# A two-layer decoder trunk: three small loads on another queue, a reordered last quarter and a split last tile

**Profile.** One profiled execution on the slowest core, in us unless ns is written; L12 is line 12 of the kernel. 1 busy time (PEld: TensorE's weight loads), 2 busy tenths in 40 slices (PEclk: granted clock), 3 DMA queues, 4 the chain that ended last, 5 costly groups with the idle time before them and its releaser, 6 DMA issues.

```text
span 960.6 us, 12967 instructions
## 1 busy us (share of the span) xinstructions
PE 947.7 (99%) x5123; PEld 810.6 (84%) x5123; DVE 683.1 (71%) x970; ACT 460.0 (48%) x587; POOL 82.5 (9%) x65
## 2 busy tenths in 40 slices
PE   8999999999999999999999999999999999999998
PEld 7878998998898898788888888888888888888877
DVE  5776766666666678977777787667666676667675
ACT  6644334334333437586666675444434434433432
POOL 1100000100000000122222220000000000010010
PEclk9999999999999999999999999999999999999999
DMA  7428682485457534143223223225676358238544
GB/s 253 128 88 232 133 248 88 89 242 152 123 114 203 157 63 132 45 115 91 76 80 90 90 79 108 89 88 132 175 219 175 104 119 260 88 89 227 167 99 121
DMA packets 99212, 128.94 MB, mean 134 GB/s; under 512 B 3201, under 2 KB 61618, under 8 KB 99162
## 3 DMA queue, kind: packets, MB, share of 16 engines
q1 hardware_dynamic: 85072, 98.31, 31.2%
q0 software_dynamic: 13984, 29.91, 16.9%
q10 hardware_dynamic: 106, 0.03, 0.0%
HBM read 126.11 MB, written 4.74 MB: 136 GB/s over the span
## 4 chain that ended last, share of the span: by engine, by line
PE 87%; DVE 7%; ACT 4%; issue 2%; DVEq 0%; ACTq 0%
PE bank L1479 27%; PE bank L1481 27%; PE bank L1480 26%; DVE w_low L960 2%; PE bank L1701 2%; PE bank L1711 2%; ACT w_high L660 1%; PE bank L1626 1%; PE bank L1737 1%; ACT w_high L597 1%; DVE h_low_buf L969 1%; ACT work L789 0%; DVE work L1360 0%; ACT h_high_buf L618 0%; ACT a_high_buf L618 0%
## 5 line engine op out<-in xcount | busy, mean ns | idle before, releaser
L1479 PE MATMUL bank<-h_high_buf,w_high 128*128 128x512 f32 x640 | 252.4, 394 | 0.7 <-DVE w_low L960 0.7
L1481 PE MATMUL bank<-h_high_buf,w_low 128*128 128x512 f32 x640 | 249.4, 390 | 0.0
L1480 PE MATMUL bank<-h_low_buf,w_high 128*128 128x512 f32 x640 | 249.2, 389 | 0.0
L960 DVE TENSOR_TENSOR w_low<-raw,w_high 128x2048 fp32r<-128x2048 f32 (+1 forms) x66 | 143.8, 2178 | 69.1 <-ACT w_high L660 48.9
L1479 PE MATMUL bank<-a_high_buf,w_high 128*128 128x256 f32 (+1 forms) x592 | 184.5, 312 | 1.4 <-DVE a_low_buf L969 0.7
L1481 PE MATMUL bank<-a_high_buf,w_low 128*128 128x256 f32 (+1 forms) x592 | 182.9, 309 | 0.0
L1480 PE MATMUL bank<-a_low_buf,w_high 128*128 128x256 f32 (+1 forms) x592 | 182.8, 309 | 0.0
L1479 PEld LDWEIGHTS bank<-h_high_buf,w_high 128*128 128x128 f32 x640 | 120.2, 188 | 28.0 <-issue 2.2
L1481 PEld LDWEIGHTS bank<-h_high_buf,w_low 128*128 128x128 f32 x640 | 120.1, 188 | 25.2
L1480 PEld LDWEIGHTS bank<-h_low_buf,w_high 128*128 128x128 f32 x640 | 120.3, 188 | 24.0
L669 ACT ACTIVATE work<-work 128x512 f32<-128x512 f32 x64 | 40.1, 632 | 177.7 <-DVE work L1019 177.7
(11 more groups left out here) (161 smaller groups left out, 1166.6 us busy)
## 6 DMA issues: line engine op xcount, KB each, us to landing
raw<-in_w_mlp_out_dram SPq DMA_DIRECT2D x24, 1024.0 KB, 6.1
raw<-in_w_mlp_out_dram POOLq DMA_DIRECT2D x24, 1024.0 KB, 9.0
raw<-in_w_mlp_in_dram SPq DMA_DIRECT2D x16, 1024.0 KB, 5.5
work<-in_w_mlp_out_dram SPq DMA_DIRECT2D x8, 1024.0 KB, 5.2
work<-in_w_mlp_in_dram SPq DMA_DIRECT2D x8, 1024.0 KB, 6.9
raw<-in_w_kv_dram SPq DMA_DIRECT2D x16, 512.0 KB, 4.0
xT<-in_w_mlp_out_dram SPq DMA_DIRECT2D x8, 1024.0 KB, 4.7
xT<-in_w_mlp_in_dram SPq DMA_DIRECT2D x8, 1024.0 KB, 6.9
```

The costliest lines, as they stand in the source:

```text
L960: dve.tensor_tensor(w_low_buf[s][:, 0:cols], src[:, 0:cols], f32(w_high_buf[s][:, 0:cols]), ALU.subtract)\
L1479: pe.matmul(acc, w_hi, m_hi, start=start, stop=False, skip_group_check=onto)
L1480: pe.matmul(acc, w_hi, m_lo, start=False, stop=False, skip_group_check=onto)
L1481: return pe.matmul(acc, w_lo, m_hi, start=False, stop=stop, skip_group_check=onto)
```

**Timings so far.**

| what | value |
|---|---|
| time, median of 3 runs | 962.38 us (961.97 to 962.42) |
| profiled execution | 962.42 us, span 960.6 us |
| TensorE busy | 947.7 us (99%), granted clock 0.998 |
| VectorE, ScalarE, GpSimd busy | 683.1, 460.0, 82.5 us |
| TensorE waits for `w_low` of L960 | 2.5 us, 4 times: 0.7 before 345 us, 0.7 and 0.2 until 690 us, 0.9 near 930 us |
| transpose of the small gains (L1610) | starts at 8.61 us, after 0.27 us idle on the last small load |
| matmul starts, 512 and 256 columns | 0.227 and 0.12 us apart |

**Task.**

```python
def _rmsnorm(x, g):
    xf = x.astype(jnp.float32)
    y = xf * lax.rsqrt(jnp.mean(xf * xf, axis=-1, keepdims=True) + EPS)
    return (y * g.astype(jnp.float32)).astype(x.dtype)

def _mlp(h, w_in, w_out):                 # w_in 1024 x 4096, w_out 4096 x 1024
    a = jnp.square(jax.nn.relu(h @ w_in))
    return a @ w_out

for l in range(DEPTH):                    # DEPTH = 2, N_A = 1
    h = _rmsnorm(x, norm_mix[l])
    if l < N_A:
        x = x + _pool_mixer(h, pool_w[l], pool_scale[l])
    else:
        x = x + _diff_attn(h, k_sh, v_sh, ...)
    x = x + _mlp(_rmsnorm(x, norm_mlp[l]), w_mlp_in[l], w_mlp_out[l])
```

**Patch.** Three of the seven small loads go from ScalarE's queue to GpSimd's, with a semaphore of their own. The low part of P5 is written in two halves, and TensorE waits for the first half before P5 and for the second at its third block. In the last quarter of both layers the low part of P2 and `add_t2` go ahead of the first `take_1`. `norm_turn` moves three kc steps (nine matmuls) later in input unit 1. The last output tile is computed, added and stored in two column halves, in two banks.

```diff
+            pool.dma_start(param_rows[48:49, :]..., q_norm...).then_inc(gains_landed, 16)
+            pool.dma_start(param_rows[49:50, :]..., k_norm...).then_inc(gains_landed, 16)
+            pool.dma_start(param_rows[50:51, :], subln[0:1, :]).then_inc(gains_landed, 16)
...
-            act.dma_start(param_rows[48:49, :]..., q_norm...).then_inc(params_landed, 16)
-            act.dma_start(param_rows[49:50, :]..., k_norm...).then_inc(params_landed, 16)
-            act.dma_start(param_rows[50:51, :], subln[0:1, :]).then_inc(params_landed, 16)
...
+            def split_t1(l, q):
+
+                u, half = u_out(l, q, P5), UNIT // 2
+                s, src = u % 2, mlp_raw[l][OUT_RAW[P5]]
+                dve.wait_ge(w_high, u + 1)
+                dve.tensor_tensor(w_low_buf[s][:, 0:half], src[:, 0:half], f32(w_high_buf[s][:, 0:half]), ALU.subtract).then_inc(t1_half_low, 1)
+                dve.tensor_tensor(w_low_buf[s][:, half:], src[:, half:], f32(w_high_buf[s][:, half:]), ALU.subtract).then_inc(w_low, 1)
...
+            def take_last():
+
+                for m in range(2):
+                    cols = slice(m * TH, (m + 1) * TH)
+                    if m == 0:
+                        dve.wait_ge(tail_done, 1)
+                        dve.wait_ge(tile_taken, taken(1, NQ - 1, P4, 1) - 2)
+                    else:
+                        dve.wait_ge(w_used, u_out(1, NQ - 1, P4) + 1)
+                    dve.tensor_tensor(out_sb[:, 3, cols], out_sb[:, 3, cols], tail_bank[m][:, cols], ALU.add).then_inc(tail_taken if m == 0 else tile_taken, 1)
...
-                split_out(l, q, P5)
+                split_t1(l, q)
                 if q == NQ - 1:
                     operands_low(l, N_IN - 1, A12)
-                take_1(l, q, 0)
-                add_t2(l, q)
-                split_out(l, q, P2)
+                    split_out(l, q, P2)
+                    add_t2(l, q)
+                    take_1(l, q, 0)
+                else:
+                    take_1(l, q, 0)
+                    add_t2(l, q)
+                    split_out(l, q, P2)
                 take_1(l, q, 1)
...
-                pe.wait_ge(w_low, u + 1)
+                if p == P5:
+                    pe.wait_ge(t1_half_low, NQ * l + q + 1)
+                else:
+                    pe.wait_ge(w_low, u + 1)
...
+                        if p == P5 and t == 0 and k == 2:
+                            pe.wait_ge(w_low, u + 1)
...
+            def last_tile(u):
+
+                tile = slice(P, 2 * P)
+                for m in range(2):
+                    for k in range(NPAIR):
+                        a_hi, a_lo = operand(a_high_flat, N_IN - NPAIR + k, A22), operand(a_low_flat, N_IN - NPAIR + k, A22)
+                        w = slice(k * S + m * TH, k * S + (m + 1) * TH)
+                        last = product(tail_bank[m][:, m * TH:(m + 1) * TH], a_hi[:, tile], a_lo[:, tile], w_high_buf[u % 2][:, w], w_low_buf[u % 2][:, w],
+                                       k == 0, k == NPAIR - 1)
+                    if m == 0:
+                        last.then_inc(tail_done, 1)
+                return last
...
-                in_unit(l, 1, hooks={(0, 4): lambda: norm_stats(NORM_MLP[l]), (1, 1): lambda: norm_turn(NORM_MLP[l])})
+                in_unit(l, 1, hooks={(0, 4): lambda: norm_stats(NORM_MLP[l]), (1, 4): lambda: norm_turn(NORM_MLP[l])})
...
-                    pe.wait_ge(params_landed, 16 * 7)
+                    pe.wait_ge(params_landed, 16 * 4)
+                    pe.wait_ge(gains_landed, 16 * 3)
```

More of the change, by code:

```diff
@@ L222, in build_program @@
         O, I = bank[0:4], bank[4:8]
+        tail_bank = (O[3], I[0])
         scratch_rows = nc.dram_tensor("bias_rows_by_distance", (H, REL), F32, kind="Internal").ap()
@@ L230, in build_program @@
         params_landed = sem("params_landed")
+        gains_landed = sem("gains_landed")
         lam_landed = sem("lam_landed")
@@ L248, in build_program @@
         second_v_low = sem("second_v_low")
+        t1_half_low = sem("t1_half_low")
+        tail_done = sem("tail_done")
+        tail_taken = sem("tail_taken")
         half_high = sem("half_high")
@@ L514, in _ @@
                     i = 2 * half + t
+                    if p == P4 and t == 1:
+                        sp.wait_ge(tail_taken, 1)
+                        sp.dma_start(out[0, i * P:(i + 1) * P, 0:TH], out_sb[:, i, 0:TH]).then_inc(out_stored, 16)
+                        sp.wait_ge(tile_taken, taken(1, NQ - 1, p, t))
+                        sp.dma_start(out[0, i * P:(i + 1) * P, TH:S], out_sb[:, i, TH:S]).then_inc(out_stored, 16)
+                        continue
                     sp.wait_ge(tile_taken, taken(1, NQ - 1, p, t))
@@ L517, in _ @@
                       .then_inc(out_stored, 16)
-            sp.wait_ge(out_stored, 16 * NF * TT)
+            sp.wait_ge(out_stored, 16 * (NF * TT + 1))
         @block.gpsimd
@@ L535, in _ @@
             pool.memset(eps[:, :], EPS).then_inc(consts_ready, 1)
+            pool.dma_start(param_rows[48:49, :].rearrange("a (c d) -> a c d", c=2), q_norm[0:1, :].unsqueeze(1).to_broadcast([1, 2, HD]))\
+                .then_inc(gains_landed, 16)
+            pool.dma_start(param_rows[49:50, :].rearrange("a (c d) -> a c d", c=2),
+                           k_norm.rearrange("(a d) -> a d", a=1).unsqueeze(1).to_broadcast([1, 2, HD])).then_inc(gains_landed, 16)
+            pool.dma_start(param_rows[50:51, :], subln[0:1, :]).then_inc(gains_landed, 16)
             def split_low(u):
@@ L1126, in out_quarter @@
                     prep_kv(range(2, 4))
-                take_4(l, q, 1)
+                if l == 1 and q == NQ - 1:
+                    take_last()
+                else:
+                    take_4(l, q, 1)
                 if l == 0 and q == NQ - 1:
@@ L1545, in out_product @@
                         pe.wait_ge(tile_taken, taken(l, q, P3, t))
+                    if l == 1 and q == NQ - 1 and p == P4 and t == 1:
+                        last = last_tile(u)
+                        continue
                     for k in range(NPAIR):
@@ L1561, in out_product @@
                                            start, stop, not fresh)
-                    last.then_inc(tile_done if t == 0 else w_used, 1)
+                    if t == 0:
+                        last.then_inc(tile_done, 1)
+                last.then_inc(w_used, 1)
+            def last_tile(u):
[9 more added lines that the diff above has]
+                return last
             def out_quarter(l, q):
```

**Forecast.** TensorE, busy 99% of the span, was taken as the bound, leaving only idle stretches and the ends to win. 0.6 - 0.25 + 1.4 + 0.1 + 0.3 = 2.15 us gave 960.2 us, range 959.2 to 961.4.

**After the run.** The kernel needs nearly the same time, 0.41% less.

The kernel takes 958.30 us (958.15 to 958.38) after the change and took 962.32 us before it in the same comparison: 4.02 us less, a ratio of 0.9959 (0.9949 to 0.9969). The prediction was 960.2 us with a range that began at 959.2; the kernel is faster, as forecast, but by nearly twice as much. The profiled execution took 958.15 us, its span is 956.4 us.

A forecast was written before the change was run, and what follows sets the result against it.

The forecast's parts named there:

- P5's halves: At P5, writing the low part in two halves was to give 0.1 us.
- The order: Last quarters: P2's low part ends about 1.5 us before it is needed, so its waits go; net 1.4 us less.
- the forecast for P6: Last quarters: P6's sum and low part come later, with about nothing to spare, costing perhaps 0.1 us each.
- `norm_turn`: Input unit 1: layer 0's 0.5 us norm wait goes, unit 3 stalls about 0.75 us; net 0.25 us worse, layer 1 unaffected.
- The start: Kernel start: three fewer DMA issues bring ScalarE's table load to about 2.6 us, squares start earlier; 0.6 us less.
- The feared opposite: Start: rows landing later by GpSimd's queue delay the gains' transpose and everything behind by 2 us or more, giving 962.7 us.
- The end: Last tile: smaller matmuls cost 0.16 us, last addition shrinks from 0.69 to 0.43, store lands sooner; 0.3 us less.

**Why the prediction was right about the direction and wrong about the size.**

In the terms used here, P5, P2 and P6 are three of the block products that make up a quarter of an MLP's output. Before each of them TensorE waits for the low part of its weights, which VectorE writes (raw weights minus high part). Undisturbed matmuls of 512 columns start 0.227 us apart.

**Main cause.** The gain comes from two parts of the change: P5's low part in two halves, and in the last quarter of each layer P2's low part ahead of the 2.28 us sum. The kernel before with these two alone took 958.23 us, against 962.36 before in the same comparison and 958.30 with everything. The halves alone gave 1.78 us (1.6 us at an equal clock), the order on top of them 2.31 us. The other parts cancel: moving `norm_turn` cost 0.50 us, the split last tile gave 0.4 us, and the moved loads gave nothing that is shown. Of the 4.0 us, 0.3 to 0.4 us is no gain of the kernel: of 33 runs of the kernel before whose clock is listed, the 17 with a mean granted clock of 0.998 took 962.4 us and the 14 with 0.999 or 1.0 took 962.0 us (medians), while five of the six runs after had 1.0.

**P5's halves, predicted 0.1 us: this term failed.** The prediction took only the waits that the list names. TensorE in fact arrived at P5 too early in every quarter of layer 1. In the list this was 0.2 us once. By the start times of neighbouring matmuls it was 0.48 us in the first quarter (0.60 and 0.33 us for twice 0.227) and 0.4 us in each of the other three, 1.7 us in all. A matmul's row is 0.39 us long and the next starts 0.227 us after it, so the first 0.16 us of any delay lies under the row before it. The Trainium skill, "Perfetto Trace Analysis", section "Per-instruction lifecycle: what the profiler-reported window actually captures", says that the end of a TensorE row is an estimate made from the instruction's size; the traces agree in so far as rows of 0.39 us start 0.227 us apart. With P5's low part written whole in the otherwise full change the kernel took 960.63 us, 2.33 us more, because a wait of 0.55 us at P5 of layer 0 appeared as well.

**The order, predicted 1.4 us: right mechanism, sized too small.** P2's low part had stood behind a sum of 2.28 us. It was priced at the listed waits of the kernel before, 0.7 and 0.91 us, less 0.2 us at P6. By start times the two places lost 0.9 and 1.2 us already there, for the same reason as at P5. And without P5's delays TensorE reaches the last P2 2.48 us sooner while P2's low part comes only 2.12 us sooner (both with the 0.46 us of the clock's dip in them), so the listed wait there grew to 1.26 us with the halves alone, 1.43 us more than the usual spacing. The order had to remove all of that, 2.6 us. It cost 0.4 us at P6 of layer 1, twice the forecast for P6 in both layers. Putting the old order back into the full change cost 2.18 us.

**`norm_turn`, predicted 0.25 us worse: sign and mechanism right, half the size.** `norm_turn` is TensorE's transpose of the norm's reciprocal root, and it comes nine matmuls later. The wait of 0.5 us in front of it went and one of 0.63 us came at input unit 3 (0.75 was forecast). The rest is VectorE's lag, which did not end at unit 3; undoing the move gave 0.50 us, about 0.4 us of it by the start times behind the first product. In layer 1 it did nothing, as said.

**The start, predicted 0.6 us less: this step failed too.** The table load did move from 4.39 to 2.58 us, but the first product waits for a low part that hangs on ScalarE's split of the pooling weights. These landed at 12.95 us before and 12.96 after, and the split began at 12.97 and 12.98. What TensorE gained in front of it became a wait of 1.4 us. With the loads back on ScalarE's queue in the otherwise full change the kernel took 958.48 us, and 958.2 us in its two runs with a clock of 1.0, which is no more than after (958.31 us). The two traces differ by 0.10 us at the first product, and by as much in the landing of the weights. The Trainium skill, "DMA: Bandwidth & Descriptors", section "Issuing engines are not separate DMA queues", says that transfers run on the same 16 DMA engines whoever issues them, and that only the issuing engine's time is saved; the traces agree with the second half: ScalarE's table load came 1.8 us earlier, while TensorE's wait for the last small load ended at 9.02 us after and at 9.19 us with the loads back.

That the trace of after stands 0.46 us ahead of the trace of before at the first product looks like most of the forecast, but it is luck of the execution: the one of before had the granted clock at 0.51 from 12.3 to 15.7 us. The kernel before with the halves alone, which left the start as it was and had the same 1.75 us of idle time ahead of the mixing matmuls, had 1.00 there, and its first product started at 16.95 us like that of after. The feared opposite, small loads so late by GpSimd's queue that they hold up the transposes, did not come: the transpose of the gains started at 8.61 to 9.19 us in the four traces with the loads on ScalarE's queue and at 8.78 to 9.08 us in the four with them on GpSimd's.

**The end, predicted 0.3 us: right, about 0.4 us.** The last addition takes 0.42 us for 0.69, the store is half as large, and addition and store together end the span 0.5 us sooner, less 0.16 us for the smaller matmuls.

**What to carry to other kernels.**

Where an engine is 99% busy, do not take its losses from the list of waits: compare the start-to-start times of neighbouring matmuls with the undisturbed spacing (0.227 us here), since a delay shorter than the rows' overlap is not listed and the stream's restart costs another 0.1 us. Two waits in series on one chain are not independent: remove the first and the second can grow (from 0.91 to 1.26 us here), so price the second with the first gone. An operation that is moved later to spare one engine a wait delays the engine behind it, and that lag must fit the slack of every later place where the two meet, not only the next one. And where a gain is under 0.5%, compare runs of equal granted clock: 0.998 against 1.0 was worth 0.4 us in the kernel before.

**What was not expected.**

The clock's dip. Of eight profiled kernels with the same mixing stage, one was granted 1.2 GHz there for 3.4 us, and it had no more idle time ahead than another that was not. Thirty-two matmuls took 5.72 us instead of 4.05, and yet this cost 0.46 us at most, since the stage behind it waited for a landing anyway. What decides on the dip is not shown. Nor is it settled whether the place of the small loads has a hand in how often it comes: of the runs whose mean clock is listed, 28 of 52 had 0.998 or less with the loads on ScalarE's queue and 7 of 30 with them on GpSimd's, but a run's mean does not say where its clock fell.

A gap of VectorE. In head 0 of the attention VectorE stood still for 0.36 us with nothing that the profile shows ahead of it, in the kernel before:

```profile
401.22 0.06 DVE L1312 MEMSET wait_cell<- 1x1 f32 x1 [0.56 <-PE bank L1711]
401.64 0.29 DVE L1316 CUSTOM_DVE_ANT_0 work<-bank,work 128x128 f32<-128x128 f32 x1 [0.36 <-issue]
```

It is there in the two kernels that write P5's low part whole and in none of the six that write it in halves, so 0.3 us of what the halves give lies here and not at P5. The list of DMA transfers from 401 to 403 us has one clue, a load of instructions that stands there in these two kernels and in none of the six others, where it stands between 395 and 398 us (queue, kind: packets, MB, share of the 16 engines):

```profile
q14 instruction: 1, 0.01, 1.0%
```

That this load makes the gap was not tried and stays open.
